# The first layer's modulation, split over the prompt's stages

## The chip, the core and the metric

One Trainium2 chip, of which one core runs the program. The metric is device time in microseconds of one execution. Everything is in float32.

## The reference

One inference step of a two-layer backbone for two token streams: a prompt of 128 tokens and a sample of 512, both 1024 wide. Each layer first forms its modulation from the conditioning, then mixes tokens in three branches merged by sigmoid gates, then sends every token through 128 of 16384 single-neuron experts, found by product keys. What matters here, cut down:

```python
mod = silu(cond) @ w_ada + b_ada                  # (., 1024) @ (1024, 6144)
sh1, sc1, g1, sh2, sc2, g2 = split(mod, 6)
h = rms_norm(x, norm1) * (1 + sc1) + sh1          # token mixing reads h
x = x + g1 * (merged(h) @ w_out)
h2 = rms_norm(x, norm2) * (1 + sc2) + sh2
x = x + g2 * peer_ffn(h2)                         # 128 rows of two tables per token
```

The prompt takes its conditioning from `c_ctx`, the sample from `c`; both go through `w_ada` together as two rows. So the six parts of the modulation are wanted at different times: shift and scale 1 at the first norm, gate 1 at the output projection, shift and scale 2 at the second norm, gate 2 only after the experts.

## The kernel before

The program writes out, for each engine, one order of work. `INSTS` lists the instances: `I` (inputs), then for each layer `A` (modulation), `P` (the prompt's token mixing, with its gates and output projection), `Q` (its product-key queries), `S` (the sample's mixing), and for each half of the sample `G` (gates) and `Q`; at the end the final norms `F`. `turn_order` gives each step of an instance its name, its place in the order (`PLACE`) and its PSUM bank: most take the next bank of the instance's ring (0, 1, 2 for `A`, `P` and `Q`). A step is opened when the earlier user of its bank has been taken away by its reader (`bank_taken`), and closed for its reader (`bank_full`). TensorE, ScalarE (ACT) and VectorE (DVE) all follow these places.

Expert work (a gathered row of table u and a dot product on DVE, an activation, a gathered row of table v and a weighted sum) is woven into the same orders by `weave` and `CUTS`, in slots of one expert each. Until the prompt's first keys are selected there is none. The second layer's `A`, `P` and `Q` run woven into the sample's experts of the first layer, `A` over slots 241 to 300.

Weights come through a ring of three slots of 1 MB in SBUF (`CHUNK`, `load`, line 850). SyncE (SP) issues their loads in program order, and waits before each until the chunk three back has been used: `used` says by which step, "full" when that step's bank is closed, "half" by the counter `half_used`. Parameter loads (25 small DMAs, `params`, line 859) stand in the same order behind the modulation's chunks. Gathers are issued by GpSimd on a queue of their own.

Before the change the modulation has 24 chunks in each layer, of 1024 rows by 256 columns (runs of 1 KB in memory); TensorE makes eight matmuls of a chunk (two rows by 256 columns, line 1003), and ACT copies the two result rows to `mod_rows` (line 1592). In `parameters`, behind the transposes of parameter rows (line 1011) and of small weights (line 1016), one step `mod` turns all 6144 columns with 48 transposes (line 1023); DVE adds the bias and forms the scales `amp` (lines 1962, 1967). Then come the first filter (line 1057), the mean for the norm (line 978), the second filter (line 1063) and the first projection `qk` (line 1073). `inputs` waits for all constants and all tokens, turns the conditioning rows (line 986) and then prompt and sample tokens with 40 transposes (line 993).

The prompt's mixing goes on with `v` (line 1081), `u` and `conv` (line 1033), the filter's spectral transforms (line 1143), `at` (line 1152), the inverse transform `idft` (line 1164), attention (`q` 1333, `K` 1341, `S` 1352, `T` 1359, `V` 1366, `Y` 1375), two groups of gates and branches (lines 1040 and 1206), the turning of the merged rows `mt` (line 1223), `out` (line 1033) and the second norm (line 978). The queries' projections are line 1040, their transposes 1401, the keys 1409. The sample's mixing begins with `past` (line 1050).

## Time and profile before

| | us |
|---|---|
| median of 3 runs | 4787.5 (4782.83 to 4791.04) |
| profiled execution | 4792.9 |
| its span, first to last instruction | 4791.1 |
| mean granted TensorE clock, share of full speed | 0.936 |

| engine | busy us | share of the span |
|---|---|---|
| TensorE | 3964.1 | 83% |
| VectorE | 3163.1 | 66% |
| GpSimd | 2560.5 | 53% |
| ScalarE | 673.1 | 14% |

The program moves 1621.66 MB, 338 GB/s over the span; the gathers' queue carries 1342.34 MB of it. Busy shares are means over stages with different limits, so they say little about one stage. A float32 matmul stands in the trace as two records, a transpose as one. A granted clock of 1.00 is 2.4 GHz, 0.50 is 1.2 GHz.

### The profile page before, as it was taken

How to read it: one execution, taken by the hardware profiler on the slowest of the kernel's cores; microseconds unless marked ns; L12 is line 12 of the kernel's file. 1: busy time of each engine (PE TensorE's matmuls, PEld its weight loads, DVE VectorE, ACT ScalarE, POOL GpSimd, SP SyncE). 2: the span in 40 equal slices, each digit the busy share in tenths (PEclk: the TensorE clock that was granted, in tenths of full speed). 3: DMA queues.
4: the chain of work that ended last, by engine and by line, in shares of the span. 5: the costliest groups of instructions: out<-in, count | busy, mean ns of one | idle time of the engine just before them, and what ended most of it. 6: DMA issues, size and time to landing. Idle time of an engine off the chain costs nothing.

```text
span 4791.1 us, 39558 instructions
## 1 busy us (share of the span) xinstructions
PE 3964.1 (83%) x12079; PEld 2051.3 (43%) x12079; DVE 3163.1 (66%) x7479; ACT 673.1 (14%) x1356; POOL 2560.5 (53%) x2570
## 2 busy tenths in 40 slices
PE   8878778779988888888777797886998898777777
PEld 3544337546544433443433443573555443322223
DVE  0258886687666754665568787767765677776763
ACT  0231360110001000110010205311100101000000
POOL 0005465356656654565556654543655666777774
PEclk9888899989999999999999898998999999999999
DMA  8559679799999999999999885887999999999997
GB/s 284 180 165 330 231 242 362 260 339 398 396 370 356 378 391 384 362 371 390 375 369 367 314 307 192 298 319 250 399 396 362 361 387 352 400 409 388 402 408 297
DMA packets 591362, 1621.66 MB, mean 338 GB/s; under 512 B 52064, under 2 KB 218544, under 8 KB 589874
## 3 DMA queue, kind: packets, MB, share of 16 engines
q0 software_dynamic: 368640, 1342.34, 73.5%
q1 hardware_dynamic: 221938, 276.62, 16.8%
q8 instruction: 101, 1.65, 0.1%
q14 instruction: 107, 0.88, 0.0%
q10 hardware_dynamic: 576, 0.16, 0.0%
HBM read 1616.16 MB, written 2.79 MB: 338 GB/s over the span
## 4 chain that ended last, share of the span: by engine, by line
PE 36%; DMA 30%; DVE 16%; POOL 7%; issue 5%; ACT 3%; DVEq 2%; SPq 1%; PEldq 0%; ACTq 0%; POOLq 0%
DMA rows<-in_peer_u_dram,idx 21%; PE ps L1514 11%; PE ps L1033 9%; DVE rows L2316 6%; POOL rows L2432 6%; PE ps L1040 4%; DMA ring<-in_w_in_dram 3%; DMA rows<-in_peer_v_dram,idx 3%; PE ps L1003 2%; PE ps L1288 1%; DMA work<-in_peer_v_dram,idx 1%; POOL work L2432 1%; DVE work L2360 1%; DMA ring<-in_w_ada_dram 1%; SPq L859 1%
## 5 line engine op out<-in xcount | busy, mean ns | idle before, releaser
L2432 POOL DMA_INDIRECT rows<-in_peer_u_dram,idx x1280 | 1307.8, 1022 | 1478.4 <-DVE dots L2316 858.8
L2316 DVE CUSTOM_DVE_ANT_0 rows<-rows,ps 128x1024 f32<-128x1024 f32 x1024 | 1247.2, 1219 | 901.5 <-DMA rows<-in_peer_u_dram,idx 886.6
L1514 PE MATMUL ps<-rows,work 128*128 128x512 f32 x2736 | 1301.2, 612 | 266.0 <-DMA rows<-in_peer_v_dram,idx 213.1
L2432 POOL DMA_INDIRECT rows<-in_peer_v_dram,idx x940 | 929.7, 989 | 540.6 <-issue 238.5
L1514 PEld LDWEIGHTS ps<-rows,work 128*128 128x128 f32 x2736 | 505.6, 194 | 972.5 <-issue 778.7
L1514 PE MATMUL ps<-work 128*128 128x512 f32 x1360 | 651.0, 609 | 95.6 <-DMA work<-in_peer_v_dram,idx 89.8
L1033 PE MATMUL ps<-h_s,ring 128*128 128x256 f32 (+1 forms) x1792 | 473.0, 425 | 65.4 <-DMA ring<-in_w_in_dram 65.3
L1514 PEld LDWEIGHTS ps<-work 128*128 128x128 f32 x1360 | 247.4, 192 | 439.6 <-issue 372.2
L1033 PEld LDWEIGHTS ps<-h_s,ring 128*128 128x128 f32 x1792 | 353.7, 198 | 190.5 <-issue 75.9
L2432 POOL DMA_INDIRECT work<-in_peer_v_dram,idx x340 | 322.3, 948 | 183.1 <-PE ps L1514 101.1
L2399 DVE TENSOR_SCALAR work<-cst,acts,g_w 128x128 f32<-128x128 f32 x1024 | 367.0, 360 | 34.9 <-PE ps L1514 10.4
L2316 DVE CUSTOM_DVE_ANT_0 rows<-rows,h_p 128x1024 f32<-128x1024 f32 x256 | 312.6, 1223 | 56.7 <-DMA rows<-in_peer_u_dram,idx 34.1
L2360 DVE SCALAR_TENSOR_TENSOR work<-rows,acts,work 128x1024 f32<-128x1024 f32 x254 | 325.4, 1281 | 20.8 <-DMA rows<-in_peer_v_dram,idx 15.0
L1033 PE MATMUL ps<-work,ring 128*128 128x256 f32 (+1 forms) x1280 | 262.1, 361 | 3.9 <-DVE work L2102 3.1
L1040 PE MATMUL ps<-ring,h_s 128*128 128x512 f32 x512 | 241.4, 617 | 19.6 <-ACT h_s L1580 15.8
L1033 PEld LDWEIGHTS ps<-work,ring 128*128 128x128 f32 x1280 | 226.2, 193 | 47.2 <-issue 16.6
L1003 PE MATMUL ps<-ring,cond_t 128*2 128x256 f32 x768 | 171.4, 381 | 17.2 <-DMA ring<-in_w_ada_dram 15.9
L1040 PEld LDWEIGHTS ps<-ring,h_s 128*128 128x128 f32 x512 | 99.7, 200 | 136.6 <-issue 115.5
L1040 PE MATMUL ps<-ring,h_p 128*128 128x512 f32 x320 | 146.9, 607 | 6.9 <-ACT h_p L1580 5.7
L1852 ACT ACTIVATE acts<-dots 128x16 f32<-128x16 f32 x80 | 17.2, 215 | 911.4 <-DVEq L2319 911.3
L2099 DVE TENSOR_TENSOR work<-work,ps 128x512 f32<-128x512 f32 x60 | 41.0, 684 | 152.9 <-PE ps L1033 91.0
L1672 ACT ACTIVATE work<-ps 128x512 f32<-128x512 f32 x60 | 35.8, 597 | 652.3 <-PE ps L1033 530.4
(283 smaller groups left out, 3359.5 us busy)
## 6 DMA issues: line engine op xcount, KB each, us to landing
ring<-in_w_in_dram SPq DMA_DIRECT2D x92, 1024.0 KB, 13.3
ring<-in_w_ada_dram SPq DMA_DIRECT2D x48, 1024.0 KB, 12.3
ring<-in_peer_wq_dram SPq DMA_DIRECT2D x48, 1024.0 KB, 10.9
ring<-in_w_out_dram SPq DMA_DIRECT2D x24, 1024.0 KB, 8.6
rows<-in_peer_u_dram,idx POOLq DMA_INDIRECT x1280, 7.9
rows<-in_peer_v_dram,idx POOLq DMA_INDIRECT x940, 7.8
ring<-in_tables_dram SPq DMA_DIRECT2D x10, 1024.0 KB, 8.1
ring<-in_w_branch_c_dram SPq DMA_DIRECT2D x16, 512.0 KB, 10.5
```

The source lines that it names most:

```text
L859: sp.dma_start(dst, src).then_inc(params_in, 16)
L1003: mm = pe.matmul(a[0:2, 0:CW], cond_t[:, 0:2, k], w[:, k, :], start=k == 0, stop=k == KC - 1)
L1033: mm = pe.matmul(a[:, b * i.W:(b + 1) * i.W], w[:, at_w + k, c0 + b * P:c0 + (b + 1) * P], rhs[k], start=k == 0, stop=k == n_rhs - 1)
L1040: mm = pe.matmul(a[:, :], lhs[4 * half + k], w[:, k, :], start=half + k == 0, stop=half * k == 3)
L1288: mm = pe.matmul(a[:, :], lat, v.prob_t[:, b, :], start=b == 0, stop=b == TILES - 1)
L1514: mm = pe.matmul(y_acc[:, cols], diag[:, e % TOPK, :], v_row_of(t, e)[:, cols], start=e == 0, stop=e == EXPERTS - 1)
L1672: took(act.activation(v.gate_s[r % ring], a[:, :], ACT.Sigmoid), i, ("gate", b, t))
L2099: took(dve.tensor_tensor(dst, gate, a, ALU.mult), i, ("branch", b, t))
L2316: dve.tensor_tensor_reduce(rows[:, s, :], rows[:, s, :], tok, 1.0, 0.0, ALU.mult, ALU.add, dots[:, e:e + 1]).then_inc(rows_u_free, 1)
L2360: ins = dve.scalar_tensor_tensor(y_p, v_row_of(t, e), acts[:, e:e + 1], y_p, ALU.mult, ALU.add)
L2399: dve.tensor_scalar(diag[:, e % TOPK, :], ident, acts[:, e:e + 1], g_w[:, t % 2, e:e + 1], ALU.mult, ALU.mult).then_inc(diag_ready, 1)
L2432: pool.indirect_dma_start(to, None, table, bass.IndirectOffsetOnAxis(ap=idx[:, t % 2, e:e + 1], axis=0)).then_inc(came, 16)
```

## The change

In both layers a chunk of the modulation becomes 256 rows by 1024 columns (runs of 4 KB): four chunks ("parts") make one of the six column groups, and accumulate in two banks, which stay open from the group's first part to its last. TensorE makes four matmuls of 512 columns from a chunk, and ACT copies two rows of 512 twice for a group.

In the first layer only groups 0 and 1 (shift 1 and scale 1, 8 chunks) stay in `A`. Group 2 goes into the prompt's mixing, one part each behind the first norm's mean, in front of `idft`, in front of `T`, and behind `Y`, in banks 6 and 7. Group 3 (banks 3, 4) follows the first group of gates, group 4 (banks 6, 7) the second. Group 5 (banks 3, 4) has its first part in front of the queries and three behind them. The step `mod` becomes three: `mod` for groups 0 and 1 behind the norm's mean, `mod2` for 2 to 4 in front of `out`, `mod5` for 5 behind the last keys. Their loads move with them in SyncE's order. In the second layer all six groups stay in `A`, and one step `mod` stays in `parameters`.

At the start the constants are split: the identity and the conditioning rows come first, the prompt's tokens behind the first chunk, the tables behind the eighth. The sample's tokens are loaded behind the prompt's transform tables and turned on TensorE in front of the prompt's gates; ACT's first step of the sample waits for them there. `mod_rows` has its own place for each layer.

```diff
 CW = 256
-N_ADA = 6 * D // CW
+ADA_GROUPS, ADA_PARTS = 6, 4
 BANK = 512
 
...
+def splits(i):
+
+    return i.l == 0 and not i.sample and i.kind in "PQ"
+
+
+def groups_of(i):
+
+    if i.kind == "A":
+        return range(ADA_GROUPS) if i.l else range(2)
+    return {"P": range(2, 5), "Q": range(5, 6)}[i.kind]
+
+
+def ada_of(l, g):
+
+    return ADAS[l] if l or g < 2 else QUERIES_P[l] if g == ADA_GROUPS - 1 else PROMPTS[l]
...
+def ada_turns(i, g, banks, o, first=0, last=4):
+    for part in range(first, last):
+        if part:
+            o.append((("adak", g, part), None))
+        else:
+            o.extend((("ada", g, half), banks[half]) for half in range(2))
+
...
+            if splits(i):
+                ada_turns(i, 3 + t, ((3, 4), (6, 7))[t], o)
     if not i.sample:
         ring(("mt", 0), ("mt", 1))
+    if splits(i):
+        ring("mod2")
...
+def ada_chunks(g, take, first=0, last=4):
+    for part in range(first, last):
+        take(("ada", g, part), ("full", ("ada", g, 1)) if part == ADA_PARTS - 1 else ("half", ("ada", g, part)))
...
-        v.ws_in, mod_rows = view(8192, 6, P), view(2048, 6 * D)
+        v.ws_in, mod_rows = view(8192, 6, P), [view(9472, 6 * D), view(2048, 6 * D)]
...
+            sp.dma_start(cst[:, K_ID:K_ID + P], consts[:, C_ID:C_ID + P]).then_inc(ident_in, 16)
+            sp.dma_start(cond_rows[0:KC, :], c.rearrange("a (k p) -> (a k) p", p=P)).then_inc(cond_in, 16)
+            sp.dma_start(cond_rows[KC:2 * KC, :], c_ctx.rearrange("(k p) -> k p", p=P)).then_inc(cond_in, 16)
+            sp.dma_start(cond_rows[2 * KC:, :], final_norm.rearrange("(k p) -> k p", p=P)).then_inc(cond_in, 16)
+
+            def prompt_rows():
+                sp.dma_start(x_rows[:, STILES, :], x_prompt[0]).then_inc(xp_in, 16)
+
+            def tables_in():
+                sp.dma_start(cst[:, K_COS:K_Z], consts[:, C_COS:C_WIN]).then_inc(consts_in, 16)
+                sp.dma_start(cst[:, K_Z:K_ALL], consts[:, C_Z:C_ALL]).then_inc(consts_in, 16)
+
+            def sample_rows():
+                sp.dma_start(x_rows[:, 0:STILES, :], x_sample[0].rearrange("(j p) d -> p j d", p=P)).then_inc(xs_in, 16)
...
+            def ada(i, g, first=0, last=4):
+                for part in range(first, last):
+                    load(i, ("ada", g, part), w_ada[i.l, part * 2 * P:(part + 1) * 2 * P, g * D:(g + 1) * D]
+                         .rearrange("(k p) n -> p k n", p=P))
+
             def weights(i):
                 l = i.l
                 if i.kind == "A":
-                    for n in range(N_ADA):
-                        load(i, ("ada", n), cols_of(w_ada, l, n * CW))
+                    for g in groups_of(i):
+                        ada(i, g, 0, 1)
+                        if l == 0 and g == 0:
+                            prompt_rows()
+                        ada(i, g, 1)
+                    if l == 0:
+                        tables_in()
                     return
                 if i.kind == "Q":
+                    if splits(i):
+                        ada(i, 5, 0, 1)
...
+                    if splits(i):
+                        sample_rows()
+                        ada(i, 2, 1)
                     gate_weights(i)
...
+                    if splits(i):
+                        ada(i, 3 + n)
...
-                pe.wait_ge(consts_in, 3 * 16)
-                pe.wait_ge(x_in, 5 * 16)
+                pe.wait_ge(ident_in, 16)
+                pe.wait_ge(cond_in, 3 * 16)
                 yield PLACE[i, "cond"]
                 a = opened(i, "cond")
                 closed(i, "cond", pe.transpose(a[:, 0:3 * KC], cond_rows[:, :], ident[0:3 * KC, 0:3 * KC]))
-                for j, kind in [(STILES, ("xp",))] + [(j, ("xs", j)) for j in range(STILES)]:
+                pe.wait_ge(xp_in, 16)
+                yield from token_rows(i, ("xp",), STILES)
+
+            def token_rows(i, kind, j):
+                for half in range(2):
+                    yield PLACE[i, kind + (half,)]
+                    a = opened(i, kind + (half,))
+                    for k in range(4):
+                        at_d = (4 * half + k) * P
+                        mm = pe.transpose(a[:, k * P:(k + 1) * P], x_rows[:, j, at_d:at_d + P], ident)
+                    closed(i, kind + (half,), mm)
+
+            def ada(i, g, first=0, last=4):
+                for part in range(first, last):
+                    yield PLACE[i, ("adak", g, part) if part else ("ada", g, 0)]
+                    w = arrived(i, ("ada", g, part), 2, D)
                     for half in range(2):
-                        yield PLACE[i, kind + (half,)]
-                        a = opened(i, kind + (half,))
-                        for k in range(4):
-                            at_d = (4 * half + k) * P
-                            mm = pe.transpose(a[:, k * P:(k + 1) * P], x_rows[:, j, at_d:at_d + P], ident)
-                        closed(i, kind + (half,), mm)
+                        a = bank_of(i, ("ada", g, half)) if part else opened(i, ("ada", g, half))
+                        for n in range(2):
+                            k = 2 * part + n
+                            mm = pe.matmul(a[0:2, :], cond_t[:, 0:2, k], w[:, n, half * BANK:(half + 1) * BANK],
+                                           start=k == 0, stop=k == KC - 1)
+                        if part == ADA_PARTS - 1:
+                            closed(i, ("ada", g, half), mm)
+                    if part < ADA_PARTS - 1:
+                        mm.then_inc(half_used, 1)
 
             def conditioning(i):
                 pe.wait_ge(cond_ready, 2)
-                for n in range(N_ADA):
-                    yield PLACE[i, ("ada", n)]
-                    w = arrived(i, ("ada", n))
-                    a = opened(i, ("ada", n))
-                    for k in range(KC):
-                        mm = pe.matmul(a[0:2, 0:CW], cond_t[:, 0:2, k], w[:, k, :], start=k == 0, stop=k == KC - 1)
-                    closed(i, ("ada", n), mm)
+                for g in groups_of(i):
+                    yield from ada(i, g)
+
+            def modulation(i, name, lo, hi):
+                yield PLACE[i, name]
+                a = opened(i, name)
+                for g in range(lo, hi):
+                    for half in range(2):
+                        pe.wait_ge(*taken_at(ada_of(i.l, g), ("ada", g, half)))
+                for n in range(lo * KC, hi * KC):
+                    mm = pe.transpose(a[:, 2 * n:2 * n + 2], mod_rows[i.l][0:2, n * P:(n + 1) * P], ident[0:2, 0:2])
+                closed(i, name, mm)
...
+                if splits(i):
+                    yield from modulation(i, "mod", 0, 2)
+                    yield from ada(i, 2, 0, 1)
...
+                if splits(i):
+                    yield from ada(i, 2, 1, 2)
...
+                    if splits(i):
+                        yield from ada(i, 2, 3)
+                        pe.wait_ge(xs_in, 16)
+                        for j in range(STILES):
+                            yield from token_rows(i, ("xs", j), j)
                     yield from gates(i)
...
+                    if splits(i):
+                        yield from ada(i, 3 + n)
...
+                if splits(i):
+                    yield from modulation(i, "mod2", 2, 5)
...
+                if splits(i):
+                    yield from ada(i, 2, 2, 3)
...
+                if splits(i):
+                    yield from ada(i, 5, 0, 1)
...
+                if splits(i):
+                    yield from ada(i, 5, 1)
+                    yield from modulation(i, "mod5", 5, ADA_GROUPS)
...
+            def ada(i, g):
+                yield PLACE[i, ("adak", g, ADA_PARTS - 1)]
+                for half in range(2):
+                    a = full(i, ("ada", g, half))
+                    lo = g * D + half * BANK
+                    took(act.copy(mod_rows[i.l][0:2, lo:lo + BANK], a[0:2, :]), i, ("ada", g, half))
 
...
-                if not i.sample:
+                    act.wait_ge(*(taken_at(PROMPTS[0], ("xs", STILES - 1, 1)) if i.sample else
+                                  taken_at(INPUT, ("xp", 1))))
+                if not i.sample and not splits(i):
...
+                    if splits(i):
+                        yield from ada(i, 2)
...
+                    if splits(i) and r == 3:
+                        yield from ada(i, 3)
...
+                if splits(i):
+                    yield from ada(i, 4)
...
+                if not i.sample:
+                    act.wait_ge(mod_ready.sem, mod_ready.after(i, 2))
...
+                if splits(i):
+                    yield from ada(i, 5)
...
+            def token_columns(i, kind, x):
+                for half in range(2):
+                    yield PLACE[i, kind + (half,)]
+                    a = full(i, kind + (half,))
+                    took(dve.tensor_copy(x[:, 4 * half:4 * half + 4, :],
+                                         a[:, :].rearrange("p (k n) -> p k n", k=4)), i, kind + (half,))
...
+            def modulation(i, name, lo, hi):
+                yield PLACE[i, name]
+                a = full(i, name)
+                cols, rows_n = slice(lo * KC, hi * KC), (hi - lo) * KC
+                took(dve.tensor_tensor(mod[:, cols, :], a[:, 2 * lo * KC:2 * hi * KC].rearrange("p (n g) -> p n g", g=2),
+                                       par[:, R_ADA + lo * KC:R_ADA + hi * KC, None].to_broadcast([P, rows_n, 2]),
+                                       ALU.add), i, name)
                 dve.drain()
                 for n, row in ((0, R_N1), (1, R_N2)):
-                    lo = (3 * n + 1) * KC
-                    dve.scalar_tensor_tensor(amp[:, n], mod[:, lo:lo + KC, :], 1.0,
-                                             par[:, row:row + KC, None].to_broadcast([P, KC, 2]), ALU.add, ALU.mult)
-                dve.drain().then_inc(mod_ready.sem, 1)
...
+                    if splits(i):
+                        for j in range(STILES):
+                            yield from token_columns(i, ("xs", j), x_s[:, :, j * P:(j + 1) * P])
...
+                if splits(i):
+                    yield from modulation(i, "mod5", 5, ADA_GROUPS)
```

## Rows read from the trace of the kernel before

**Rows 1.** The page's chain that ended last, shares of the span by engine.
```profile
PE 36%; DMA 30%; DVE 16%; POOL 7%; issue 5%; ACT 3%; DVEq 2%; SPq 1%; PEldq 0%; ACTq 0%; POOLq 0%
```

**Rows 2.** Windows: length, busy us (records) of each engine, clock, transfer share, GB/s.
```profile
6.00:14.00 8.00, 0.00 (x0) 0.00 (x0) 0.00 (x0) 0.00 (x0) 0.00 (x0) 1.00 1.00 381
100.00:110.00 10.00, 4.42 (x21) 1.56 (x19) 0.00 (x0) 0.72 (x2) 0.00 (x0) 0.91 0.99 226
110.00:122.00 12.00, 11.20 (x74) 10.30 (x74) 3.76 (x14) 3.19 (x10) 0.00 (x0) 0.50 0.63 209
...
100.00:200.00 100.00, 81.17 (x422) 59.81 (x421) 26.00 (x76) 27.42 (x66) 0.00 (x0) 0.80 0.48 146
...
1690.00:1900.00 210.00, 182.70 (x592) 70.72 (x591) 110.73 (x267) 15.01 (x32) 108.34 (x115) 0.97 1.04 390
```

**Rows 3.** The chain in order of time, 0 to 100 us: start, length, what.
```profile
3.80 10.23 DMA rows<-in_x_sample_dram
...
21.45 72.62 PE ps L1003 x336
```

**Rows 4.** TensorE's timeline, 14 to 132 us: start, length, operation, records, idle before.
```profile
14.37 7.08 PE L993 MATMUL ps<-cst,rows 128*128 128x128 f32 x40
21.38 83.04 PE L1003 MATMUL ps<-ring,cond_t 128*2 128x256 f32 x384
110.80 0.42 PE L1011 MATMUL ps<-cst,par_rows 94*128 94x94 f32 x1 [6.38 <-DMA f_w<-in_b_filt_w_dram]
...
112.43 5.28 PE L1023 MATMUL ps<-cst,work 2*128 2x2 f32 x48
...
124.58 7.52 PE L1073 MATMUL ps<-ring,h_p 128*128 128x416 f32 x16 [2.18 <-ACT h_p L1580]
```

**Rows 5.** SyncE's timeline: first and last of the 25 parameter loads.
```profile
94.50 0.58 SPq L859 DMA_DIRECT2D par_rows<-in_b_ada_dram  x1
...
104.14 2.67 SPq L859 DMA_DIRECT2D f_w<-in_b_filt_w_dram  x3
```

**Rows 6.** TensorE's timeline, 160 to 331 us: the steps behind idle time.
```profile
164.02 2.05 PE L1164 MATMUL ps<-ring,work 128*128 128x128 f32 x8 [2.30 <-DVE work L2054]
...
179.15 0.63 PE L1359 MATMUL ps<-cst,work 128*128 128x128 f32 x4 [3.84 <-DVE work L2216]
...
188.00 15.07 PE L1040 MATMUL ps<-ring,h_p 128*128 128x512 f32 x32
...
218.14 13.90 PE L1040 MATMUL ps<-ring,h_p 128*128 128x512 f32 x32
...
247.43 1.06 PE L1223 MATMUL ps<-cst,work 128*128 128x128 f32 x8 [1.66 <-DVE work L2102]
...
271.29 9.22 PE L1040 MATMUL ps<-ring,h_p 128*128 128x512 f32 x16 [5.71 <-ACT h_p L1580]
...
320.68 10.12 PE L978 MATMUL ps<-work,mean_w 128*128 128x512 f32 x16 [8.89 <-DVE top_p L2141]
```

**Rows 7.** Timelines of VectorE (two rows) and ScalarE (one).
```profile
123.54 1.70 DVE L1923 TENSOR_TENSOR h_p<-x_p,root 128x128 f32<-128x128 f32 x8
...
322.88 0.42 DVE L1976 COPY work<-ps 128x256 f32<-128x256 f32 x1
...
1688.35 0.22 ACT L1852 ACTIVATE acts<-dots 128x16 f32<-128x16 f32 x1 [17.88 <-DVEq L2319]
```

**Rows 8.** Transfers, 1690 to 1900 us, and in the last row 1500 to 1600.
```profile
q0 software_dynamic: 16401, 59.74, 73.1%
q1 hardware_dynamic: 22264, 21.98, 30.9%
...
ring<-in_w_ada_dram SPq DMA_DIRECT2D x20, 1024.0 KB, 22.3
...
ring<-in_peer_wq_dram SPq DMA_DIRECT2D x4, 1024.0 KB, 12.3
```

**Rows 9.** TensorE's timeline at the second layer's parameters.
```profile
1924.35 0.42 PE L1011 MATMUL ps<-cst,par_rows 94*128 94x94 f32 x1 [14.95 <-DMA f_w<-in_b_filt_w_dram]
```

More of the change, by code:

```diff
@@ L170, in turn_order @@
     if kind == "I":
-        ring("cond", *[("xp", n) for n in range(2)], *[("xs", j, n) for j in range(STILES) for n in range(2)])
+        ring("cond", *[("xp", n) for n in range(2)])
         return o
     if kind == "A":
-        ring(*[("ada", n) for n in range(N_ADA)])
+        for g in groups_of(i):
+            ring(("ada", g, 0), ("ada", g, 1))
+            o.extend((("adak", g, part), None) for part in range(1, ADA_PARTS))
         return o
@@ L195, in turn_order @@
                 ring(("pqt", j, c), ("key", j, c))
+        if splits(i):
+            ada_turns(i, 5, (3, 4), o, 1)
+            ring("mod5")
         return o
@@ L214, in turn_order @@
         ring(("cos", j), ("sin", j))
-    ring(*[("at", j) for j in tiles], *[("idft", n) for n in range(two)])
+    ring(*[("at", j) for j in tiles])
+    if splits(i):
+        ada_turns(i, 2, (6, 7), o, 1, 2)
+    ring(*[("idft", n) for n in range(two)])
     if s:
@@ L289, in chunk_order @@
     if i.kind == "A":
-        for n in range(N_ADA):
-            take(("ada", n), ("full", ("ada", n)))
+        for g in groups_of(i):
+            ada_chunks(g, take)
         return o
     if i.kind == "Q":
+        if splits(i):
+            ada_chunks(5, take, 0, 1)
         for c in range(GROUPS):
@@ L1017, in parameters @@
                     closed(i, ("turned", n), mm)
-                yield PLACE[i, "mod"]
-                a = opened(i, "mod")
-                for n in range(N_ADA - 3, N_ADA):
-                    pe.wait_ge(*taken_at(ADAS[i.l], ("ada", n)))
-                for n in range(6 * KC):
-                    mm = pe.transpose(a[:, 2 * n:2 * n + 2], mod_rows[0:2, n * P:(n + 1) * P], ident[0:2, 0:2])
-                closed(i, "mod", mm)
+                if not splits(i):
+                    yield from modulation(i, "mod", 0, ADA_GROUPS)
             def blocks_of(i, name, w, c0, rhs, n_rhs, at_w=0, more=()):
@@ L1588, in conditioning @@
             def conditioning(i):
-                for n in range(N_ADA):
-                    yield PLACE[i, ("ada", n)]
-                    a = full(i, ("ada", n))
-                    took(act.copy(mod_rows[0:2, n * CW:(n + 1) * CW], a[0:2, 0:CW]), i, ("ada", n))
+                for g in groups_of(i):
+                    yield from ada(i, g)
+            def ada(i, g):
[4 more added lines that the diff above has]
+                    took(act.copy(mod_rows[i.l][0:2, lo:lo + BANK], a[0:2, :]), i, ("ada", g, half))
             def mix(i):
@@ L1908, in inputs @@
             def inputs(i):
-                for kind, x, cols in [(("xp",), x_p, slice(0, P))] + \
-                        [(("xs", j), x_s, slice(j * P, (j + 1) * P)) for j in range(STILES)]:
-                    for half in range(2):
-                        yield PLACE[i, kind + (half,)]
-                        a = full(i, kind + (half,))
-                        took(dve.tensor_copy(x[:, 4 * half:4 * half + 4, cols],
-                                             a[:, :].rearrange("p (k n) -> p k n", k=4)), i, kind + (half,))
+                yield from token_columns(i, ("xp",), x_p)
+            def token_columns(i, kind, x):
[4 more added lines that the diff above has]
+                                         a[:, :].rearrange("p (k n) -> p k n", k=4)), i, kind + (half,))
             def normalise(i, which):
@@ L1983, in mix @@
                 normalise(i, 0)
+                if splits(i):
+                    yield from modulation(i, "mod", 0, 2)
                 yield PLACE[i, "filt2"]
@@ L2103, in gates @@
                 ins.then_inc(merged_ready.sem, 1)
+                if splits(i):
+                    yield from modulation(i, "mod2", 2, 5)
                 for n in range(D // CW):
```

65 lines of the change are left out of this document (45 added, 20 removed).

## The prediction

> **What bounds the kernel now.** I read the page first, then the stretches of 100 us, then the early stretch instruction by instruction, and last the transfers of the second layer's modulation. On the page no engine is busy for the whole span, and the chain that ended last is shared: TensorE has 36% of it, transfers 30% [rows 1]. So it has to be asked stage by stage. In the stretch from 1690 to 1900 us the transfer engines are full (share 1.04); in the second hundred they are at 0.48, and there TensorE's own order carries the chain [rows 2]. The chain of the first 110 us is one wait for the sample's tokens, the token transposes, and then nothing but the modulation's matmuls [rows 3]. The reader should see that all later work, the experts too, starts after this: what the early stretch gains, later stages keep unless one of them has a cause of its own to lose it.
>
> TensorE's early order [rows 4]: it waits to about 14 for the sample tokens [rows 3]; 40 transposes of 0.177 us; 24 modulation chunks (two records to each of 8 matmuls) in 83.04 us, so 3.46 us each; then 6.38 us idle until the last parameter has landed. SyncE issues the 25 parameter loads from 94.50 to 106.81, right behind the last chunk's load, which goes out when TensorE is three chunks from its end [rows 5]. Then the prompt's stages, which have holes: 2.30, 3.84, 1.66, 5.71 and 8.89 us among others, each with its releaser [rows 6]. The holes are where moved work can hide.
>
> **The front.** PE no longer waits for 2 MB of sample tokens and the tables. Ahead of the prompt's own tokens stand small rows, one 1 MB chunk and 0.5 MB of tokens, 1.65 MB; the engines moved 381 GB/s at this place [rows 2], so 4.3 us after the first 3 us: about 8. Eight transposes take 1.4, and the chunks start at 9.5 instead of 21.4: **-11.9**. A new chunk is 256 rows by 1024 columns, four matmuls of 512 columns; eight of 256 before have the same columns, and a 512-column matmul shows 0.86 us (32 records, 16 matmuls, in 13.9 at 218 us) against 0.43 [rows 4, 6]. So a chunk stays at 3.46 us, and 16 fewer take **-55.4** from the front, which ends at 37.2. The parameters: the last load now goes out at 9.5 + 5 x 3.46 = 26.8, two table loads come in between (0.9 us to issue, an estimate from the 0.58 of the first parameter), then the same 12.3 us of issue: 40. Landing took 4.0 us after that; the stretch 100:110 was already full (share 0.99), so I add the 3.2 us that 1.2 MB of tables need at 381 GB/s [rows 2, 5]. TensorE starts the parameters at 47 instead of 110.8, and waits 9.8 us instead of 6.4: **+3.4**. Bounds 44 to 50.
>
> **From the parameters to the first projection.** Before: 13.8 us (110.80 to 124.58), with 48 modulation transposes in 5.28 us ahead of the filter and the norm [rows 4]. Now 16 of them stand behind the norm, and one chunk behind these. DVE's own part of the modulation comes behind its eight products (1.7 us [rows 7]) and is two small operations with their drains, estimated at 0.5, so the first scaled row comes 2.2 us later behind the norm; on TensorE the chunk fills the hole but may run at the granted clock of 0.50 that this stretch shows [rows 2], 6.9 us. I take **-1.5** (0 to -3).
>
> **The chunks between the stages.** Chunk 2.1 goes into the hole of 2.30: **+1.2**. Chunk 2.2 goes into the 3.84 before the probabilities' transposes: 0, and 3.5 if its load is late. Its slot is given back by the third convolution, before the spectral products of the 164.02 row, and the engines are half empty, so I keep 0. Chunk 2.3 has no hole: +3.5, and 32 token transposes of 0.177 are 5.7: **+9.2** (DVE, idle there, copies each half while the next is turned). Group 3 stands between two groups of gates on a TensorE that had no idle there: 4 x 3.46 = **+13.8**. Group 4 likewise, less the 1.66 of waiting for DVE's merge that it now covers: **+12.2**. Half of the modulation's transposes and ACT's two copies ahead of the mt copies: **+2.0** [rows 6].
>
> **The queries.** Chunk 5.0 hides in the 5.71 between norm and queries. The 16 records behind that hole took 9.22, where 32 such records took 13.90 at 218 us, 6.95 for 16: TensorE ran below full speed there [rows 6]. With less idle ahead I take **-1.5** (0 to -2.2). The last three chunks (10.4) and eight transposes go into the 8.89 in front of the sample's norm. Queued behind them on TensorE are the sample's past keys, first filter and norm. mod5 has its bank back only after DVE has finished the last keys, at 322.88, so the norm starts about 324.5 instead of 320.68; but its 16 records of 512 columns took 10.12 us and need 6.95 from a busy TensorE [rows 6, 7]. Net **+0.6** (to +3.8 if the clock is low again). ACT's squares of the sample tokens move behind its two copies of group 5, and the first of them is still done before the norm can start.
>
> Sum to the experts' start: -11.9 - 55.4 + 3.4 - 1.5 + 1.2 + 9.2 + 13.8 + 12.2 + 2.0 - 1.5 + 0.6 = **-27.9**. All good bounds together give -35, all bad ones -16.
>
> **The second layer.** Its 24 chunks stay where they were, but a chunk is now 256 runs of 4 KB instead of 1024 of 1 KB, in a stretch whose transfer engines are full. There the 1 KB loads moved 21.98 MB in 30.9% of 210 us (2.95 us/MB), the 4 KB gathers 59.74 MB in 73.1% (2.57) [rows 8]. On 25.2 MB that is 9.6 us of engine time. A chunk landed in 22.3 us, loads of 2 KB runs in a crowded stretch in 12.3, and TensorE then waited 14.95 for the parameters queued behind the chunks [rows 8, 9]. I take 6 of the 9.6, since TensorE is 87% busy there (182.70 of 210 us [rows 2]) and next in line, and 4 of the 14.95: **-10** (0 to -15).
>
> The Trainium skill, "DMA: Bandwidth & Descriptors", section Specifications, says that runs of 512 B and more already go at line rate. By it the second layer's term is nothing and the sum -27.9. The trace disagrees (2.95 against 2.57 us/MB), and the row decides.
>
> **The rivals.** *Main:* holes cover as said, second layer -10. The profiled execution took 4792.9, so 4755.0; it stands 5.4 above the median of the runs shown, 4787.5, so **4749.6** there (own range 4740 to 4760). Chance 0.55.
> *Run length changes nothing:* the shorter time per MB belongs to the gathers' queue and not to the run. For it: the two are different queues, and whole stretches that mix 1 KB loads hold 390 GB/s. Against: 2 KB runs land sooner. Only the front is left: 4787.5 - 27.9 = 4760. Chance 0.22. This is where the rule of the Trainium skill, Specifications of "DMA: Bandwidth & Descriptors", would put the time.
> *The second layer gives all:* the 9.6 and the whole 14.95: 4787.5 - 27.9 - 24.6 = 4735. The chain there runs through the parameters' issue; against it, SyncE paces that, and experts fill most of the wait. Chance 0.08.
> *The holes do not cover:* the chunks come late each time, because three slots now carry 16 MB more and 2 MB of tokens beside them, and every chunk costs its full 3.46. Then 55.4 + 5.7 come back, with 4 of clock and landing: the front is worth only 2 us, 4776 with the second layer's 10. Against it: the share of 0.48 [rows 2]. Chance 0.10.
> *Slower:* in the second layer a group holds two of the three banks until its fourth chunk, so the next group's first chunk waits for ACT's copies, one chunk back where it was three; if ACT stands at an expert's wait then, TensorE stops with the experts' sums behind it. Five boundaries; it decides from (38 + 9.6)/5 = 9.5 us each. An ACT wait of that kind there was 17.88 [rows 7]: five of them cost 89, 4839. Against it: 20 chunks in 210 us are 10.5 us apiece [rows 8], so ACT has some 7 us after a group's last chunk before the next one asks for the bank. Chance 0.05.
>
> **How the numbers follow.** 0.2% is 9.6 us, about what a measurement here can tell from no change. Faster takes main, run length, all, and half of "do not cover": 0.90. Same 0.05, slower 0.05. The range goes from the case of all to just short of "do not cover": 4734 to 4772, which leaves out about 0.15 and the tails.
>
> **What would show it.** Right: first transposes of prompt tokens near 8, chunks near 9.5 to 37, parameters near 47, the gates' first matmul near 133 (188.00 before, 55 earlier), the sample's norm near 296 (320.68 before) and done in 7 us, second-layer chunks landing in about 10 us with no 15 us wait behind them. Wrong: holes that keep their length with the chunks beside them, a sample's norm that starts later than 310, or TensorE in the second layer waiting for ACT's copies at the group boundaries.

## The result and the profile after

The kernel after took 4753.15 us (median of four runs, 4739.41 to 4754.63), the kernel before 4786.55 beside it (four runs, 4782.83 to 4791.04). The ratio is 0.9923, 95% interval 0.9903 to 0.9944: about 37 us less (27 to 46), 33 by the medians. The forecast was 4749.6, with a range of 4734 to 4772. The profiled execution took 4751.95 us, its span is 4750.1 (before: 4791.1).

TensorE's timeline of the kernel after (start, length, operation, records, idle before and its releaser):

```profile
8.94 1.97 PE L1089 MATMUL ps<-cst,rows 128*128 128x128 f32 x8 [4.87 <-DMA rows<-in_x_prompt_dram]
10.84 28.57 PE L1100 MATMUL ps<-ring,cond_t 128*2 128x512 f32 x64
47.26 0.42 PE L1127 MATMUL ps<-cst,par_rows 94*128 94x94 f32 x1 [7.85 <-DMA f_w<-in_b_filt_w_dram]
...
54.50 3.60 PE L1100 MATMUL ps<-ring,cond_t 128*2 128x512 f32 x8
...
58.38 5.85 PE L1188 MATMUL ps<-ring,h_p 128*128 128x416 f32 x16
...
98.28 1.16 PE L1281 MATMUL ps<-ring,work 128*128 128x128 f32 x8
99.27 3.74 PE L1459 MATMUL ps<-work,uq 128*128 128x128 f32 x32
...
110.73 0.63 PE L1487 MATMUL ps<-cst,work 128*128 128x128 f32 x4 [0.32 <-DVE work L2382]
...
120.25 4.48 PE L1089 MATMUL ps<-cst,rows 128*128 128x128 f32 x32
124.87 13.97 PE L1151 MATMUL ps<-ring,h_p 128*128 128x512 f32 x32
...
152.51 13.89 PE L1100 MATMUL ps<-ring,cond_t 128*2 128x512 f32 x32
166.33 14.00 PE L1151 MATMUL ps<-ring,h_p 128*128 128x512 f32 x32
...
194.00 13.90 PE L1100 MATMUL ps<-ring,cond_t 128*2 128x512 f32 x32
207.82 1.09 PE L1347 MATMUL ps<-cst,work 128*128 128x128 f32 x8
...
233.35 8.83 PE L1151 MATMUL ps<-ring,h_p 128*128 128x512 f32 x16 [2.24 <-ACT h_p L1713]
...
270.73 10.46 PE L1100 MATMUL ps<-ring,cond_t 128*2 128x512 f32 x24
281.95 0.62 PE L1119 MATMUL ps<-cst,work 2*128 2x2 f32 x8 [0.76 <-ACT work L1730]
284.77 0.44 PE L1161 MATMUL ps<-cst,past 128*128 128x128 f32 x2 [2.19 <-DVE mod L2117]
...
286.37 8.55 PE L1071 MATMUL ps<-work,mean_w 128*128 128x512 f32 x16
...
304.51 8.41 PE L1188 MATMUL ps<-ring,h_s 128*128 128x416 f32 x16 [6.77 <-ACT h_s L1713]
...
1883.14 0.42 PE L1127 MATMUL ps<-cst,par_rows 94*128 94x94 f32 x1 [15.73 <-DMA f_w<-in_b_filt_w_dram]
```

The reader should set these beside [rows 4, 6, 9], and the row of 99.27 (the prompt's attention heads) beside this one of the kernel before:

```profile
165.86 5.58 PE L1333 MATMUL ps<-work,uq 128*128 128x128 f32 x32
```

Eight chunks at the front take 28.57 where 24 took 83.04; the parameters come at 47.26 in place of 110.80. The holes of 2.30 and 3.84 and the wait of 1.66 ahead of the mt copies have gone (0.32 is left of one), the 5.71 ahead of the queries is 2.24, and the 8.89 ahead of the sample's norm is filled by three chunks. Two groups of chunks stand in full between the gates: 13.89 and 13.90. The last row is the wait for the second layer's parameters, as long as it was.

The page's transfer views of 1650 to 1860 us, which answer [rows 8] (packets, MB, share of the 16 engines' time; then issues, KB, median us to landing):

```profile
q0 software_dynamic: 16422, 59.81, 72.5%
q1 hardware_dynamic: 7407, 22.89, 28.4%
...
ring<-in_w_ada_dram SPq DMA_DIRECT2D x21, 1024.0 KB, 9.2
```

A third as many packets carry the chunks, at 2.61 us per MB (0.284 x 210 / 22.89) where it was 2.95, and a chunk lands in 9.2 us in place of 22.3. TensorE's waits for these chunks in the kernel before, 1690 to 1900 us (us in total, times, longest); after, no such wait is left:

```profile
PE ps L1003 <- DMA ring<-in_w_ada_dram: 15.9, 7, 3.9
```

### The profile page after: what moved, and what is told of

Same layout as the page of the kernel before. It is cut to its first block, busy times and chain, and to the rows that moved or that the text cites. A ratio compares the mean times of both kernels' runs of the same rounds, so it can differ in the third digit from the quotient of the medians.

```text
span 4750.1 us, 38748 instructions
## 1 busy us (share of the span) xinstructions
PE 3958.5 (83%) x11695; PEld 2007.7 (42%) x11695; DVE 3161.9 (67%) x7481; ACT 669.8 (14%) x1332; POOL 2552.1 (54%) x2570
## 4 chain that ended last, share of the span: by engine, by line
DMA 31%; PE 30%; DVE 17%; POOL 10%; issue 6%; ACT 3%; DVEq 2%; SPq 1%; PEldq 0%; ACTq 0%; POOLq 0%; PEld 0%
DMA rows<-in_peer_u_dram,idx 24%; PE ps L1144 8%; POOL rows L2598 8%; PE ps L1647 7%; DVE rows L2482 7%; PE ps L1151 3%; DMA ring<-in_w_in_dram 3%; DMA rows<-in_peer_v_dram,idx 3%; PE ps L1100 2%; POOL work L2598 1%; PE ps L1414 1%; DVE work L2526 1%; SPq L931 1%; DMA work<-in_peer_v_dram,idx 1%; ACT work L1919 1%
## 5 line engine op out<-in xcount | busy, mean ns | idle before, releaser
L1100 PE MATMUL ps<-ring,cond_t 128*2 128x512 f32 x384 | 171.6, 596 | 1.4 <-DVE work L2307 1.4
## 6 DMA issues: line engine op xcount, KB each, us to landing
ring<-in_w_branch_c_dram SPq DMA_DIRECT2D x16, 512.0 KB, 10.5
```

The costliest lines, as they stand in the source:

```text
L1100: mm = pe.matmul(a[0:2, :], cond_t[:, 0:2, k], w[:, n, half * BANK:(half + 1) * BANK], start=k == 0, stop=k == KC - 1)
```

## The experiments

All ratios are against the kernel before, run on the same chip, with the 95% interval.

| kernel | median us | ratio |
|---|---|---|
| e0_again: the change once more | 4755.38 | 0.9925 (0.991 to 0.994) |
| e1_form_only | 4779.24 | 0.998 (0.997 to 0.999) |
| e8_second_new | 4789.13 | 1.0003 (0.9991 to 1.0015) |
| e11_second_new_again | 4783.51 | 0.9996 (0.9983 to 1.0008) |
| e10_first_new | 4784.52 | 1.0003 (0.999 to 1.0015) |
| e2_second_old | 4756.94 | 0.9928 (0.9914 to 0.9943) |
| e3_fill | 4777.80 | 0.9983 (0.9968 to 0.9997) |
| e9_fill_sample | 4753.79 | 0.9944 (0.9924 to 0.9963) |
| e4_tokens_front | 4763.18 | 0.9952 (0.9935 to 0.997) |
| e5_params_early | 4754.39 | 0.9931 (0.9919 to 0.9943) |
| e6_params_spread | 4749.34 | 0.992 (0.9907 to 0.9933) |
| e7_both | 4753.48 | 0.9923 (0.9908 to 0.9938) |

**Which part makes the gain: split or form?** The kernel after, unchanged:

> The changed kernel once more, as the reference for the runs beside it. Theory: what the front gained is kept to the end, so about 4750 us, 33 to 40 below the kernel before, and the sample's first projection starts near 304.5 on TensorE (340.4 before). Rival, that the difference of the two medians was mostly scatter from run to run: then a difference under 20 us here.

It gained 32 us by the medians and 36 by the ratio, so the gain is no scatter. But the sample's first projection started at 308.48, 4 us later than in the other trace of the same kernel. The chunk behind the prompt's norm took 6.5 us there (55.78 to 62.3, at a granted clock of 0.55), and 3.60 in the rows above. A single trace of the front is not good to a few us.

The new form of a chunk without the split (shortened; the edit also brings all tokens and tables back to the front, as in the kernel before):

```diff
 def splits(i):
-    return i.l == 0 and not i.sample and i.kind in "PQ"
+    return False
...
-        return range(ADA_GROUPS) if i.l else range(2)
+        return range(ADA_GROUPS)
```

> The new form of a chunk (256 rows by 1024 columns, runs of 4 KB) in both layers, but no split: all 24 chunks of the first layer at the front, sample tokens and tables loaded ahead of them as before. Theory, the split makes the front's gain: the first projection of the sample starts within 4 us of 340.4, and what is left against the kernel before is the second layer's part alone, which the traces of before and after put at 5 to 10 us after the experts began: 4777 to 4782. Rival, the form itself makes the gain, by 512-column matmuls in place of 256-column ones and longer runs: 24 chunks at the front in well under 83 us and a time near 4755.

TensorE's timeline of e1_form_only:

```profile
21.66 82.56 PE L1104 MATMUL ps<-ring,cond_t 128*2 128x512 f32 x192
```

The front took as long as before (chunks from 21.66 to 104.2), and the time fell by about a quarter of the gain (0.002 of 0.0075; 0.003 at the end of its interval). So the split makes most of the gain. The first projection stood at 333.93, though, 6.5 before the 340.40 of the kernel before, with the same work ahead of it. To see which form did that, each layer's alone was tried, without the split (`i.l` picks the layer; the lines below are of e8 and e11, with old chunks in the first layer and new ones in the second; e10 has it the other way round):

```diff
+    if i.kind == "A" and not i.l:
+        for n in range(24):
+            take(("adac", n), ("full", ("adac", n)))
+        return o
     if i.kind == "A":
         for g in groups_of(i):
             ada_chunks(g, take)
```

> The kernel before, but the second layer's 24 chunks in the new form (256 rows by 1024 columns, runs of 4 KB, groups of four in two banks); the first layer is as before, with its 24 chunks at the front. Two readings. First, its early stretch is the same work as in the kernel before, so the start of the sample's first projection tells how much that moment scatters: theory, 333 to 341, since the steps' granted clock falls out differently from execution to execution; rival, 340 within 1 us, and then the gain of 6.5 that the form alone showed there was the first layer's form. Second, the time is that of the second layer's form alone: theory from the pairs of traces so far, 3 to 8 us faster than before (10 gained over the chunks' stage, half of it given back over the next tile); rival, run length brings nothing: within 2 us.

> The second layer's new form alone, once more, to narrow its price: 1.0003 (0.9991 to 1.0015) so far, and from four pairs of traces 4 to 5 us up to the first layer's last tile but one. Theory: 0.9985 to 1.0005, a gain of 0 to 5 us, where the forecast had 10. Rival, the forecast's 10: a ratio of 0.998 or less.

> The kernel before, but with the new form of a chunk in the first layer alone (24 chunks at the front, groups of four, runs of 4 KB, 512-column matmuls); second layer as before. Of both layers' form together the runs gave a ratio of 0.998 (0.997 to 0.999), of the second layer's alone 1.0003 (0.9991 to 1.0015). Theory, the difference is scatter, for the traces show no difference in the front (chunks from 21.7 to 104.2, and from 22.0 to 105.0 with the old form; sample's first projection at 333.9 and 334.5): within 4 us of the kernel before. Rival, the first layer's form is worth 8 to 10 us by some way that one trace does not show: 4778 to 4781.

Over the five traces with the old order of the front (before, e1, e8, e10, e11) the first projection started at 340.40, 333.93, 334.53, 340.74 and 335.12, a mean of 336.9. Over the four with the new order (after, e0, e2, e6) it started at 304.51, 308.48, 311.82 and 304.89, a mean of 307.4. The front's gain is 29.5 us by these means (standard error 2.3), not the 35.9 of the first pair of traces; the spans of the same nine traces differ by 30.4 (4784.2 and 4753.8 in the mean), so no part of it is seen to be lost by the end.

The reader should note how these numbers sort. The first layer's form makes no difference (333.93 beside 334.53 and 335.12, 340.74 beside 340.40), but the second layer's sorts them without exception: its old form has the two latest of the five (before, e10) and the latest of the four (e2). With the same form on both sides the front's gain is 28.8 (old) and 28.6 (new), and the first pair, which changes both, adds some 6 us. None of the second layer's chunks has run by then. The two late traces of the old order had a granted clock of 0.90 and 0.91 from 120 to 300 us, the other three 0.93 and 0.94. Whether this is chance in nine traces or has a cause was not tested.

In time, neither layer's form alone shows anything (three intervals that hold 1). That the two together gave 0.998 doesn't follow from the parts; scatter from one measuring to the next is likely, and it stays open.

**The second layer's run length.** The change, with the second layer's chunks as before:

> The changed kernel, but the second layer's 24 chunks in the old form (1024 rows by 256 columns, runs of 1 KB, one ACT copy each). Theory, the second layer's part is real and comes from the runs' length: chunk landing goes back to about 22 us, TensorE waits some 16 us for chunks again, and the time is 5 to 10 above the changed kernel. Rival, run length changes nothing there and the part that the two traces show is scatter: within 2 us of the changed kernel. Second rival, the group's form costs something at the group boundaries that the longer runs hide: then faster than the changed kernel.

Transfers of e2_second_old, 1650 to 1860 us:

```profile
q0 software_dynamic: 16263, 59.21, 72.7%
q1 hardware_dynamic: 21845, 22.00, 30.9%
...
ring<-in_w_ada_dram SPq DMA_DIRECT2D x21, 1024.0 KB, 20.0
```

TensorE's waits of e2_second_old, 1650 to 1900 us (us in total, times, longest):

```profile
PE ps L1150 <- DMA f_w<-in_b_filt_w_dram: 17.4, 1, 17.4
PE ps L1126 <- DMA ring<-in_w_ada_dram: 11.4, 3, 5.8
```

The stage went back as the theory said (2.95 us per MB, landing 20.0, waits of 11.4), but the time did not: 0.9928 against 0.9925. Where it goes is seen between the first layer's tile sums (ScalarE's copy of each sample tile's result). From the first sum to the second, the stretch that holds the chunks, takes 415.7 to 420.6 us in the eight traces with the new form and the parameters behind the chunks, 424.9 to 430.1 in the four with the old form. From the second to the third takes 432.2 to 438.1 against 423.7 to 433.0. Both together: 853.6 in the mean (849.5 to 858.2) against 857.4 (853.7 to 861.4). The chunks' stage gains 9 us in the mean (418.5 against 427.5), the next tile takes 5 of them back (435.1 against 430.0), and three timed comparisons (e8, e11, e2 beside e0) can't tell the rest from nothing. A fourth does not fit them: e1 beside e10, which differ in the second layer's form alone but ran on two chips, gives 0.998 against 1.0003, 11 us.

**The clock.** The kernel before with idle matmuls where the change put chunks; nothing is loaded or moved:

```diff
+            def fill(i, n):
+                if i.l == 0:
+                    pe.wait_ge(bank_taken[6], 1)
+                    for k in range(n):
+                        pe.matmul(ps[0:2, 6 * BANK:7 * BANK], cond_t[:, 0:2, k % KC], cst[:, K_COS:K_COS + BANK],
+                                  start=True, stop=True)
...
+                if i.sample:
+                    fill(i, 8)
```

> The kernel before, with idle matmuls into bank 6 (512 columns each, their product thrown away) where the change put chunks: 4 behind the prompt's norm, 4 ahead of the inverse transform, 4 ahead of the probabilities' transposes, 4 ahead of the queries, 8 ahead of the sample's norm; no load is added and nothing is moved. Theory, the 8 us that the front gained beyond the forecast come from a TensorE that is kept busy and so runs the same steps at a higher granted clock: the sample's first projection starts 3 to 8 us earlier than 340.4 though there is more work, the sample's norm takes 8.5 in place of 10.1, and the queries' 16 matmuls near 7.5. Rival, the steps got shorter because weights and constants landed at other times: the steps keep their lengths and the fillers cost what does not fit in the holes, 0 to 8 us later.

TensorE's timeline of e3_fill, where the fillers are L1000:

```profile
122.71 3.65 PE L1000 MATMUL ps<-cst,cond_t 128*2 128x512 f32 x8
126.28 0.43 PE L1074 MATMUL ps<-work,f_w 64*64 64x128 f32 x2
126.64 5.85 PE L1084 MATMUL ps<-ring,h_p 128*128 128x416 f32 x16
...
164.77 1.16 PE L1177 MATMUL ps<-ring,work 128*128 128x128 f32 x8
...
305.48 9.55 PE L1000 MATMUL ps<-cst,cond_t 128*2 128x512 f32 x16
314.96 7.13 PE L978 MATMUL ps<-work,mean_w 128*128 128x512 f32 x16
```

With more work, the prompt's first projection takes 5.85 (7.52 in [rows 4]), the inverse transform 1.16 (2.05 in [rows 6]) and the sample's norm 7.13 (10.12). All three lie outside what the five traces of the old order show (7.52, 1.40 to 2.05, 9.87 to 10.16). Windows of the kernel before and of e3_fill (length, busy us of each engine, clock, transfer share, GB/s):

```profile
164.00:171.40 7.40, 7.38 (x41) 7.28 (x41) 3.14 (x8) 0.00 (x0) 0.00 (x0) 0.61 0.43 144
...
164.80:169.50 4.70, 4.70 (x42) 4.58 (x42) 2.41 (x5) 0.00 (x0) 0.00 (x0) 1.00 0.52 158
```

The granted clock over the inverse transform and the first heads is 1.00 where the kernel before had 0.61; 1.00 is 2.4 GHz, and 0.61 a mix of that and 1.2 GHz. The first projection of the sample started at 331.69, 5.2 before the mean of the old order but only 2.2 before its earliest. The time fell by 8 us, with an interval that just leaves out 1; as the 0.998 of e1 was not borne out by its halves, this alone would not carry the claim, and the lengths of the steps do. So part of what moved chunks cost is paid back by the steps behind them; the queries (8.83) did not get the 7.5 that was expected.

The same on the kernel after, in three holes of the sample's own stage:

```diff
                     a = opened(i, ("qk", j))
+                    if j == 0:
+                        fill(i, a, 5)
```

> The changed kernel, with idle matmuls (two rows, 512 columns, product overwritten by the stage's own) in three holes of the first layer's sample stage: 5 ahead of its first projection (hole 6.77), 5 ahead of the turning of the convolutions' product (hole 9.79), 4 ahead of the inverse transform (hole 4.70). Theory, a TensorE that idles is granted half speed in the step behind: the first projection's 16 matmuls take 5.8 in place of 8.4 to 8.7, the inverse transform's 32 take 14 in place of 16.4, and 3 to 8 us of it reach the end, 4746 to 4752. Rival, TensorE is not what ends last in this stage (DVE and transfers are): the steps get shorter and the holes behind them longer, within 2 us. Second rival, the fillers run at half speed themselves and overrun the holes: slower by 2 to 5.

TensorE's timeline of e9_fill_sample, fillers at L1110:

```profile
295.39 4.45 PE L1110 MATMUL ps<-cst,cond_t 128*2 128x512 f32 x10
302.14 5.91 PE L1195 MATMUL ps<-ring,h_s 128*128 128x416 f32 x16 [2.29 <-ACT h_s L1724]
...
345.87 29.28 PE L1149 MATMUL ps<-h_s,ring 128*128 128x512 f32 x64 [7.25 <-DMA ring<-in_w_in_dram]
...
469.41 3.59 PE L1110 MATMUL ps<-cst,cond_t 128*2 128x512 f32 x8 [1.39 <-issue]
472.93 14.00 PE L1292 MATMUL ps<-ring,work 128*128 128x512 f32 x32
486.77 1.02 PE L1378 MATMUL ps<-work,cst 128*128 128x512 f32 x2
491.81 3.21 PE L1386 MATMUL ps<-work,uq 128*128 128x512 f32 x4 [4.02 <-DVE work L2246]
```

The same steps of e0_again:

```profile
308.48 8.70 PE L1188 MATMUL ps<-ring,h_s 128*128 128x416 f32 x16 [6.77 <-ACT h_s L1713]
...
352.92 30.57 PE L1144 MATMUL ps<-h_s,ring 128*128 128x512 f32 x64 [5.17 <-DMA ring<-in_w_in_dram]
...
480.02 16.42 PE L1281 MATMUL ps<-ring,work 128*128 128x512 f32 x32 [4.70 <-DVE work L2213]
...
499.60 1.96 PE L1375 MATMUL ps<-work,uq 128*128 128x512 f32 x4 [2.31 <-DVE work L2235]
```

The steps got as short as the theory said (5.91 for 8.70, 14.00 for 16.42), at a clock of 1.00 in place of 0.66 and 0.85. The time did not fall. The waits behind grew: 7.25 for the weights where e0_again had 5.17, 4.02 for VectorE where it had 2.31. The first rival holds: at these steps TensorE is not what ends last.

**The tokens and the parameters.** The sample's tokens back at the front:

```diff
                             prompt_rows()
+                            sample_rows()
...
+                pe.wait_ge(xs_in, 16)
+                for j in range(STILES):
+                    yield from token_rows(i, ("xs", j), j)
```

> The changed kernel, but the sample's 2 MB of tokens are loaded behind the prompt's and turned at the front again, ahead of the chunks, in place of ahead of the prompt's gates. Theory, by the terms of the forecast's sum: the chunks start 8 to 10 us later (19 to 21 against 10.9) and the 4.5 us of transposes ahead of the gates go, so the gates start 4 to 6 us later than in the changed kernel; 2 to 6 us slower at the end. Rival, the front is so loosely tied to the end that 5 us there are not seen: within 2 us.

TensorE's timeline of e4_tokens_front:

```profile
14.46 6.01 PE L1091 MATMUL ps<-cst,rows 128*128 128x128 f32 x32 [3.14 <-DMA rows<-in_x_sample_dram]
20.40 27.63 PE L1102 MATMUL ps<-ring,cond_t 128*2 128x512 f32 x64
```

The chunks started 9.4 us later than in e0_again, the gates at 129.87 (124.87, 125.82 and 128.62 in after, e0 and e2), the sample's first projection at 313.62, 6.2 above the mean of the new order. The time was 8 us above e0_again by the medians, 13 by the ratios: the direction as expected, the size at or above the upper end. The two intervals just touch (0.9935 and 0.994), so it is likely and not certain.

The parameters earlier, in the first layer, the second, and both:

```diff
+                            ada(i, g, 1, 3)
+                            params(0)
+                            ada(i, g, 3)
```

```diff
+                    if i.l and g:
+                        ...
+                        for dst, src in later[0:2]:
+                            sp.dma_start(dst, src).then_inc(params_in, 16)
```

> The changed kernel, but the first layer's 25 parameter loads are issued behind the fourth chunk's load in place of behind the eighth's and the tables. Theory, the 7.9 us that TensorE waits at the front for the last parameter (43.0 to 47.3 in all) are on the path of everything behind: the wait goes, the prompt's norm starts 6 to 8 us earlier, and the sample's first projection with it; 4746 to 4750. Rival, the last chunks then land as much later as the parameters were early (25 issues of about 0.5 us stand ahead of four chunk loads): the wait moves into the chunks, and the time is within 3 us of the changed kernel.

> The changed kernel, but the second layer's parameter loads are issued two behind each chunk load from the second group on, in place of all behind the last chunk. Theory, the 15.4 to 15.7 us that TensorE waits for these parameters are partly covered by experts and partly on the path: the wait goes, and 4 to 10 us of it reach the end (4746 to 4752). Rival, experts and transfers fill it all: the wait goes and the time stays within 3 us of the changed kernel, because transfers bound the stretch. Second rival, parameter loads between chunk loads delay these and TensorE waits for chunks again: slower by up to 10.

> The changed kernel with both layers' parameters issued earlier, as in the two runs beside it. Theory: the two add up, 4738 to 4746. Rival, that neither wait is on the path: within 3 us of the changed kernel.

TensorE's timeline of e5_params_early:

```profile
25.99 19.03 PE L1105 MATMUL ps<-ring,cond_t 128*2 128x512 f32 x40 [3.85 <-DMA ring<-in_w_ada_dram]
45.77 0.27 PE L1132 MATMUL ps<-cst,par_rows 94*128 94x94 f32 x1 [0.76 <-ACT work L1735]
```

TensorE's timeline of e6_params_spread:

```profile
1793.78 6.14 PE L1112 MATMUL ps<-ring,cond_t 128*2 128x512 f32 x8 [9.78 <-DMA ring<-in_w_ada_dram]
...
1875.59 0.25 PE L1139 MATMUL ps<-cst,par_rows 94*128 94x94 f32 x1
...
1887.07 5.28 PE L1131 MATMUL ps<-cst,work 2*128 2x2 f32 x48 [8.86 <-DVE par L2109]
```

The step of this last row, `mod`, in the kernel after:

```profile
1887.48 3.39 PE L1119 MATMUL ps<-cst,work 2*128 2x2 f32 x48
```

In e5_params_early the wait went, half of it into a chunk (3.85); the sample's first projection came at 300.23, 7 us before the mean. Yet the time is that of the change. Some 3 of the 7 us are lost in the sample's attention (its sums over values span 147.0 us, 531.67 to 678.65, against 143.5 to 143.9 in after, e0, e2 and e6), and its next tiles were among the slowest; why, stays open. In e6_params_spread the 15 us wait is gone, but 9.78 came back as a wait for a chunk and 8.86 as one for VectorE, whose copy of the parameters stands behind experts that wait for their gathers (it ran at 1886.76). So `mod` began at 1887.07, where it had begun at 1887.48: the wait was moved, not taken away. The stretch to the second tile sum got 430.65 us long, the next one 421.34 short: together 852.0, as in e0_again (851.8). So neither edit changed when the tiles end. Both edits together add nothing, and no version stands apart from the change by more than the intervals.

## Why the prediction was right, and where it was not

The front's terms, against the first pair of traces (each number is the change of one stretch between two events, after less before):

| step of the sum | forecast | measured |
|---|---|---|
| start | -11.9 | -10.5 |
| 16 chunks out of the front | -55.4 | -54.5 |
| parameters | +3.4 | +1.5 |
| parameters to first projection | -1.5 | -2.7 |
| chunk 2.1 | +1.2 | +0.5 |
| chunk 2.2 | 0 | -2.7 |
| chunk 2.3 and tokens | +9.2 | +5.3 |
| group 3 | +13.8 | +11.3 |
| group 4 | +12.2 | +12.2 |
| modulation ahead of mt | +2.0 | +1.6 |
| queries | -1.5 | -0.3 |
| sample's norm | +0.6 | +2.4 |
| sum | -27.9 | -35.9 |

*The mechanism of the front* was right step by step: holes cover chunks 2.1, 2.2 and 5.0, the groups between the gates cost their full length, mod5 holds the past keys back (2.19 for VectorE). Prompt tokens at 8.94, chunks from 10.8 to 39.4, parameters at 47.26 are where the forecast had them; the gates (124.87 for 133) and the sample's norm (286.37 for 296) came earlier. Over nine traces the sum is -29.5, within 2 us of the forecast. That so small a difference came out is in part luck: single steps miss by up to 3.9 us in the first pair, and its sum by 8. The forecast also added up its bounds wrongly: those that it names give -33 and -15, not -35 and -16; nothing else was worked out from them.

*What was mis-sized* is mostly the clock. The sum counted the moved chunks at their own length and gave the steps behind them 1.5 twice and 3.2 at the sample's norm (10.12 to 6.95). In the traces more steps behind get shorter: 5.58 to 3.74 for the prompt's heads, 15.07 to 13.97 for the first gates; e3_fill shows that busy time alone does this to such steps. The norm went the other way: it took 8.55 and not 6.95, which is most of the 1.8 that this term is worse. Of the 2.5 that group 3 is better, 1.23 is no clock but a wait for weights, at 211.17 in the kernel before, that is gone. And the sum ends too early to see that the sample's first projection, the next step, takes 8.4 to 8.7 in the four traces of the new order and 7.4 to 7.5 in the five of the old. The trace of before was one of those with many slow steps (340.40 against a mean of 336.9), which makes the pair look 6 us better than the mean does.

*The parameters* waited 7.85 us, not 9.8: the last one went out at 42.9 in place of 40, but landed 4.3 us after that, without the 3.2 us that the tables were to add.

*The second layer's -10 is the step that failed.* Its first half, that longer runs take less engine time, is what the rows show: 2.61 us per MB against 2.95. By the Trainium skill, "DMA: Bandwidth & Descriptors", section Specifications, runs of 512 B and more are already at line rate. These rows disagree with it for 1 KB runs beside gathers, while the time at the end comes out as it would by that rule. What failed is "next in line": that TensorE's wait for chunks is on the path. The waits of 15.9 us went, their stage got 9 shorter, and the tile behind gave 5 of these back; three timed comparisons put the term between 7 us slower and 8 us faster, around nothing (the fourth, 11 us faster, stays unexplained). That the full transfers of both stages set their end is argued from their share, 0.97 to 0.99, and from e6_params_spread; no run tests it alone. The other half, 4 of the 14.95 us behind the parameters, failed outright: the wait is 15.73, for SyncE still issues them behind the last chunk, and moving it (e6_params_spread) brought nothing.

So the rival *run length changes nothing* had the right outcome for this layer by a wrong mechanism (the rate did change), and its 4760 is 7 us above the time. The main case had the total within 6 us (4753.15 and 4755.38 against 4749.6): the front gave 1.6 us more than the forecast, the second layer, as far as the traces and times tell, some 6 to 10 less. The total alone does not part the two cases: 4753.15 lies 3.6 from the one and 6.9 from the other. *The holes do not cover* and *slower* are refuted: in after and e0_again chunks in the holes came in time, and TensorE never waited for ScalarE's copies at a group's boundary.

## What to carry to other kernels

Work moved off a serial front into holes paid in full here where its loads came early, and where there was no hole it cost its own length. In a stretch where transfers are full for hundreds of us (0.97 to 0.99 here), a wait of TensorE that goes is no gain until the sum over the next stage has moved too: compare two stages, not one. Before taking one trace's steps as prices, look at how far the same step moves between executions; here the front alone moved by 7 us.

## What the hardware showed that was not expected

Idle matmuls ahead of a step make it faster: the 16 records (8 matmuls) of the sample's norm took 7.13 us behind fillers and 10.12 without; the clock of the sample's first projection went from 0.66 to 1.00. And a front with the same order of work falls out in more than one way: two traces of the kernel after put one event at 304.51 and 308.48, and five traces of the old order put it at 333.9 to 335.1 three times and at 340.4 and 340.7 twice.
